# A decoder layer on 8 cores: where ten input tiles are normalised and turned relative to the first GLU blocks

**Profile.** How to read it: one execution, slowest core, us unless ns; L and a number is a source line. 1 busy time by engine, 2 the same in 40 slices (tenths; PEclk the granted TensorE clock), 3 DMA queues, 4 the chain that set the end, 5 groups by cost and what they waited for, 6 DMA issues and landing times.

```text
span 2334.3 us, 34389 instructions; the slowest of 8 cores (2312.0 to 2334.3 us)
## 1 busy us (share of the span) xinstructions
PE 2060.4 (88%) x14076; PEld 1211.0 (52%) x14124; DVE 820.7 (35%) x1761; ACT 437.2 (19%) x899; POOL 89.1 (4%) x171
## 2 busy tenths in 40 slices
PE   1239999479999999999888999999999999999994
PEld 1225565356666566665344566644566654566541
DVE  1341135356665422223687111134111124211088
ACT  1211000235554311110256100000000100010012
POOL 0000000000000000000000000000000000000000
PEclk9999999689999999999999999999999999999997
DMA  8997544576764336336535365523366323443432
GB/s 152 212 197 113 81 83 65 93 119 110 121 111 82 79 66 109 72 73 138 151 126 127 73 146 126 127 55 72 73 113 125 59 51 72 86 82 69 82 117 90
DMA packets 36410, 239.14 MB, mean 102 GB/s; under 512 B 4896, under 2 KB 7872, under 8 KB 8512
## 3 DMA queue, kind: packets, MB, share of 16 engines
q0 software_dynamic: 24944, 171.58, 42.1%
q1 hardware_dynamic: 11312, 65.36, 9.0%
HBM read 388.18 MB, written 25.70 MB: 177 GB/s over the span
## 4 chain that ended last, share of the span: by engine, by line
PE 75%; DVE 10%; DMA 9%; ACT 3%; issue 2%; SPq 0%; DVEq 0%; ACTq 0%; POOL 0%; POOLq 0%
PE ps L509 55%; PE ps L559 9%; DMA ring<-wa 4%; PE ps L654 4%; PE ps L774 3%; DMA modD<-rowsb 2%; DMA ring<-wo 2%; DMA sink<-sinkd 1%; DVE tW L1181 1%; DVE XS L1199 1%; DVE XS L1197 1%; PE ps L610 1%; ACT zt L904 1%; ACT zt L897 1%; PE ps L657 1%
## 5 line engine op out<-in xcount | busy, mean ns | idle before, releaser
L509 PE MATMUL ps<-mergedT,ring 128*128 128x384 bf16 x4224 | 692.3, 327 | 11.4 <-DVE XS L1183 5.7
L509 PEld LDWEIGHTS ps<-mergedT,ring 128*128 128x128 bf16 x4224 | 414.7, 98 | 288.4 <-issue 17.3
L509 PE MATMUL ps<-uT,ring 128*128 128x384 bf16 x1536 | 252.1, 326 | 0.0
L509 PE MATMUL ps<-ring,hT 128*128 128x512 bf16 x1128 | 247.4, 379 | 1.3
L559 PE MATMUL ps<-uT,ring 128*128 128x384 bf16 (+2 forms) x1247 | 215.0, 335 | 12.3 <-DVE uT L1002 12.3
L509 PEld LDWEIGHTS ps<-uT,ring 128*128 128x128 bf16 x1536 | 150.2, 98 | 99.4 <-issue 0.2
L509 PEld LDWEIGHTS ps<-ring,hT 128*128 128x128 bf16 x1152 | 112.7, 98 | 135.7
L559 PEld LDWEIGHTS ps<-uT,ring 128*128 128x128 bf16 x1248 | 122.9, 99 | 104.0 <-issue 20.6
L1256 DVE TENSOR_TENSOR hT<-ps,tA 128x384 bf16<-128x384 f32 x66 | 36.8, 558 | 305.9 <-PE ps L509 299.2
L1256 DVE TENSOR_TENSOR hT<-ps,tB 128x384 bf16<-128x384 f32 x66 | 36.8, 558 | 300.1 <-PE ps L509 300.1
L943 ACT ACTIVATE tA<-ps 128x384 f32<-128x384 f32 x66 | 32.5, 492 | 550.3 <-PE ps L509 550.3
(11 more groups left out here) (180 smaller groups left out, 1912.7 us busy)
## 6 DMA issues: line engine op xcount, KB each, us to landing
ring<-w POOLq DMA_DIRECT2D x78, 1024.0 KB, 9.2
ring<-wa POOLq DMA_DIRECT2D x48, 1024.0 KB, 11.3
ring<-wgt POOLq DMA_DIRECT2D x16, 1024.0 KB, 9.3
xs<-xin SPq DMA_DIRECT2D x10, 1024.0 KB, 15.1
XS<-xin SPq DMA_DIRECT2D x9, 1024.0 KB, 5.0
x1D<-XS SPq DMA_DIRECT2D x9, 1024.0 KB, 4.3
XR<-x1D SPq DMA_DIRECT2D x9, 1024.0 KB, 4.9
y_main<-XR SPq DMA_DIRECT2D x9, 1024.0 KB, 3.9
```

The costliest lines, as they stand in the source:

```text
L509: ins = e.matmul(out, lhsT=lhsT, rhs=rhs, start=(i == 0), stop=(i == len(pairs) - 1))
```

**Timings so far.**

| what | value |
|---|---|
| measured time, median of three (lowest, highest) | 2329.47 us (2326.34, 2379.83) |
| profiled execution, its own time | 2335.79 us |
| span of the slowest core (others from 2312.0) | 2334.3 us |
| TensorE busy over the span | 2060.4 us, 88% |
| TensorE waits for `csT` (silu of the conditioning vector), 0 to 200 us | 41.8 us, once |
| TensorE waits for ada tiles, 0 to 200 us | 51.5 us, 10 times |
| TensorE waits for turned x tiles (`zt`), 0 to 200 us | 27.6 us, 5 times |
| TensorE waits for the modulated `uT`, 0 to 200 us | 12.3 us, 12 times |
| first unbroken run of GLU matmuls begins | 176.08 us |
| DMA share, 0 to 40, 40 to 80, 80 to 110, 110 to 130 us | 0.89, 0.89, 1.00, 1.03 |

**Task.**

```python
def decoder_layer(x, c, pos, attend, conv_prev, w_ada, b_ada, w_in, ...):
    mod = jnp.dot(jax.nn.silu(c), w_ada) + b_ada
    sh1, sc1, g1, sh2, sc2, g2 = jnp.split(mod[:, None, :], 6, axis=-1)
    u = layer_norm(x) * (1 + sc1) + sh1
    proj = jnp.dot(u, w_in)
    q, k, v, glu_a, glu_b, gate_a, gate_b = jnp.split(proj, SPLITS, axis=-1)
    q = rope(q.reshape(B, S, N_Q_HEADS, HEAD_DIM), pos)
    k = rope(k.reshape(B, S, N_KV_HEADS, HEAD_DIM), pos)
    attn, k_state, v_state = attend(q, k, v, sinks)
    glu = glu_a * jax.nn.sigmoid(glu_b)
    conv_in = jnp.concatenate([conv_prev, glu], axis=1)
    conv = jax.nn.silu(layer_norm(causal_depthwise(conv_in, w_dw, b_dw), cn_gain, cn_bias))
    merged = jax.nn.sigmoid(gate_a) * jnp.dot(attn, w_br_attn) + jax.nn.sigmoid(gate_b) * jnp.dot(conv, w_br_conv)
    x = layer_norm(ALPHA * x + g1 * jnp.dot(merged, w_out), ln1_gain, ln1_bias)
    u2 = layer_norm(x) * (1 + sc2) + sh2
    h = jax.nn.silu(jnp.dot(u2, w_ffn_gate)) * jnp.dot(u2, w_ffn_up)
    x = layer_norm(ALPHA * x + g2 * jnp.dot(h, w_ffn_down), ln2_gain, ln2_bias)
```

**Modification.** Four x tiles are turned between the ada tiles (after the 4th, 6th, 8th and 10th); the loads of the others begin when the 12th ada tile has been used. The tiles 4 to 6 are turned after the first column group of two GLU blocks, the tiles 7 to 9 after the first two groups of some. The first four GLU blocks run by column group, the others as before. Scale and shift are applied by column group. `craw` and `bT` have semaphores of their own. `sgt` and `gf` lie in the place of `qT` instead of that of `xs`, so that VectorE waits for the last stores of `gf` before the q projection's rotary step.

```diff
@@ -34,10 +34,20 @@
     out, t = [], 0
     for k in range(16):
         out.append(("ada", k % 2, k // 2))
-        while t < 10 and (t + 1) * 16 <= (k + 1) * 10:
+        if k in (3, 5, 7, 9):
             out.append(("T", t))
             t += 1
     return out
+
+
+def glu_order():
+
+    out = [("glu", 0, 0), ("glu", 1, 0), ("T", 4), ("T", 5), ("T", 6), ("glu", 2, 0), ("glu", 3, 0), ("glu", 0, 1), ("glu", 1, 1),
+           ("T", 7), ("T", 8), ("T", 9), ("glu", 2, 1), ("glu", 3, 1)]
+    return out + [("glu", i, 2) for i in range(4)] + [("glu", i, c) for i in range(4, 8) for c in range(3)]
+
+
+GIDX = {(i, c): k for k, (i, c) in enumerate([x[1:] for x in glu_order() if x[0] == "glu"])}
 
 
 def pieces():
@@ -219,6 +229,7 @@
         ring_in = [landed(f"ring{i}_in") for i in range(NRING)]
         wo_in = [landed(f"wo{i}_in") for i in range(5)]
         dx_in, du_in = landed("dx_in"), landed("du_in")
+        c_in, b_in = landed("c_in"), landed("b_in")
         const_in, ident_in, mask_in, rope_in = landed("const_in"), landed("ident_in"), landed("mask_in"), landed("rope_in")
         state_in, cache_in = landed("state_in"), landed("cache_in")
         xs_in = [landed(f"xs{i}_in") for i in range(2)]
@@ -303,8 +314,8 @@
         cm = place("cm", [128, 3, 384], F32, TM)
         cr = place("cr", [128, 3, 384], F32, TM + 4608)
         xs = [place(f"xs{i}", [128, D], F32, YO + 8192 * i) for i in range(2)]
-        sgt = [place(f"sgt{i}", [128, 416], F32, YO + 1664 * i) for i in range(2)]
-        gf = [place(f"gf{i}", [128, 384], F32, YO + 3328 + 1536 * i) for i in range(2)]
+        sgt = [place(f"sgt{i}", [128, 416], F32, QO + 1664 * i) for i in range(2)]
+        gf = [place(f"gf{i}", [128, 384], F32, QO + 3328 + 1536 * i) for i in range(2)]
         rt = [place(f"rt{i}", [128, 512], F32, YO + 6400 + 2048 * i) for i in range(4)]
         kcT = place("kcT", [128, 2, 16, 128], BF16, YO + 16384)
         vcb = place("vcb", [128, 16, 256], BF16, YO + 24576)
@@ -395,9 +406,11 @@
 
         def sp_program(e):
             sp = Lane(e, None, final)
-            const_in.up(e.dma_start(out=craw[:], in_=cT))
-            const_in.up(e.dma_start(out=bT[:], in_=badaT.rearrange("p (v c) -> p v c", v=4)))
+            c_in.up(e.dma_start(out=craw[:], in_=cT), "all")
+            b_in.up(e.dma_start(out=bT[:], in_=badaT.rearrange("p (v c) -> p v c", v=4)), "all")
             for t in range(10):
+                if t == 4:
+                    sp.wait_ge(pe_done, ("ada", 1, 5))
                 if t >= 2:
                     sp.wait_ge(act_done, ("z", t - 2))
                     sp.wait_ge(xs_in[t % 2], t - 2)
@@ -540,29 +553,37 @@
 
             pe.wait_ge(ident_in, "ident")
             pe.wait_ge(act_done, "silu")
+            def turn_x(t):
+                pe.wait_ge(act_done, ("z", t))
+                turn(("T0", t), zt0[t % 2])
+
             for item in start_order():
                 if item[0] == "ada":
                     ada_cols(item[1], item[2], ALL)
                 else:
-                    pe.wait_ge(act_done, ("z", item[1]))
-                    turn(("T0", item[1]), zt0[item[1] % 2])
-
-            def proj(name, i, chunks, ws):
+                    turn_x(item[1])
+
+            def proj(name, i, chunks, ws, cs=(0, 1, 2)):
                 r = slot(name, i) if i is not None else slot(name)
                 rv = r[:].rearrange("p (k c) -> p k c", c=256)
-                for c, (lo, hi) in enumerate(chunks):
+                for c in cs:
+                    lo, hi = chunks[c]
                     for w in ws:
                         u = (name, i, c, w)
                         p = ps[take(u)]
                         for kc in range(16):
-                            pe.wait_ge(dve_done, ("u", kc))
+                            pe.wait_ge(dve_done, ("u", c, kc))
                             ins = e.matmul(p[:, 0:hi - lo], lhsT=rv[:, kc, w * 128:(w + 1) * 128], rhs=uT[:, kc, lo:hi],
                                            start=(kc == 0), stop=(kc == 15))
                         pe_done.up(ins, u)
 
-            for i8 in range(8):
-                proj("glu", i8, GCH, (1, 0))
-                release("glu", i8)
+            for kind, *a in glu_order():
+                if kind == "T":
+                    turn_x(a[0])
+                else:
+                    proj("glu", a[0], GCH, (1, 0), (a[1],))
+                    if a[1] == 2:
+                        release("glu", a[0])
             proj("k", None, KCH, (0, 1))
             release("k")
             r = slot("v")[:].rearrange("p (k c) -> p k c", c=256)
@@ -793,7 +814,7 @@
                 act.wait_ge(pe_done, u)
                 return ps[bank.get(u, 0)]
 
-            act.wait_ge(const_in, "all")
+            act.wait_ge(c_in, "all")
             act.go(e.activation(out=csT[:].rearrange("p k c -> p (k c)"), in_=craw[:], func=AF.Silu), "silu")
 
             def z0(t):
@@ -804,26 +825,40 @@
                     act.wait_ge(pe_done, ("T0", t - 2))
                 act.go(e.activation(out=zt0[t % 2][:], in_=xs[t % 2][:], func=AF.Identity, bias=nmr0[:, t % 2:t % 2 + 1], scale=rstd0[:, t % 2:t % 2 + 1]), ("z", t))
 
+            def turned0(t):
+                u = ("T0", t, 0)
+                p = psum(u)
+                act.go(e.activation(out=uT[:, 0:8, t * 128:(t + 1) * 128], in_=p[:].bitcast(BF16).rearrange("p (k c) -> p k c", c=128), func=AF.Copy), ("free", u))
+
             z0(0)
             for item in start_order():
                 if item[0] == "T":
                     t = item[1]
-                    if t + 1 < 10:
+                    if t < 3:
                         z0(t + 1)
-                    u = ("T0", t, 0)
-                    p = psum(u)
-                    act.go(e.activation(out=uT[:, 0:8, t * 128:(t + 1) * 128], in_=p[:].bitcast(BF16).rearrange("p (k c) -> p k c", c=128), func=AF.Copy), ("free", u))
-            act_done.note("start")
-
-            for i8 in range(8):
-                for c, (lo, hi) in enumerate(GCH):
-                    u = ("glu", i8, c, 1)
-                    k = 3 * i8 + c
-                    p = psum(u)
-                    if k >= 2:
-                        act.wait_ge(dve_done, ("sgt", k - 2))
-                    act.go(e.activation(out=sgt[k % 2][:, 0:hi - lo], in_=p[:, 0:hi - lo], func=AF.Sigmoid), ("free", u))
-                    act_done.note(("sgt", k))
+                    turned0(t)
+
+            for kind, *a in glu_order():
+                if kind == "T":
+                    t = a[0]
+                    if t not in (6, 9):
+                        z0(t + 1)
+                    turned0(t)
+                    continue
+                i8, c = a
+                lo, hi = GCH[c]
+                k = GIDX[(i8, c)]
+                if (i8, c) in ((0, 0), (0, 1)):
+                    z0(4 if c == 0 else 7)
+                u = ("glu", i8, c, 1)
+                p = psum(u)
+                if k == 0:
+                    act.wait_ge(dve_done, ("nmr", 3))
+                if k >= 2:
+                    act.wait_ge(dve_done, ("sgt", k - 2))
+                act.go(e.activation(out=sgt[k % 2][:, 0:hi - lo], in_=p[:, 0:hi - lo], func=AF.Sigmoid), ("free", u))
+                act_done.note(("sgt", k))
+            act.wait_ge(const_in, "all")
             for t in range(10):
                 u = ("v", t)
                 p = psum(u)
@@ -956,10 +991,9 @@
 
             dve.go(e.memset(onesf[:], 1.0 / 1024))
             dve.go(e.memset(eps_t[:], EPS))
-            dve.wait_ge(const_in, "all")
+            dve.wait_ge(b_in, "all")
             dve.go(e.tensor_scalar(out=bT[:, 1, :], in0=bT[:, 1, :], scalar1=1.0, scalar2=None, op0=ALU.add))
             dve.go(e.tensor_scalar(out=bT[:, 3, :], in0=bT[:, 3, :], scalar1=1.0, scalar2=None, op0=ALU.add), "bT")
-            dve.go(e.tensor_scalar(out=nsink[:], in0=sink[:], scalar1=-1.0, scalar2=None, op0=ALU.mult))
 
             def ada_cols(v, b):
                 u = ("ada", v, b)
@@ -984,41 +1018,72 @@
                 dve.step(e.tensor_scalar(out=nmr0[:, t % 2:t % 2 + 1], in0=mv[:, 0:1], scalar1=rstd0[:, t % 2:t % 2 + 1], scalar2=-1.0,
                                          op0=ALU.mult, op1=ALU.mult), ("nmr", t))
 
+            def modulate(c, kc):
+
+                if kc == 0:
+                    dve.wait_ge(act_done, ("free", ("T0", 3 * c + 3, 0)))
+                lo, hi = KCH[c]
+                hi = min(hi, 1152)
+                x = uT[:, kc, lo:hi]
+                dve.step(e.tensor_scalar(out=x, in0=x, scalar1=mod1[:, 1, kc, 0:1], scalar2=mod1[:, 0, kc, 0:1], op0=ALU.mult, op1=ALU.add), ("u", c, kc))
+                if c == 2:
+                    v = uT[:, kc, 1152:1280].rearrange("p (t s) -> p t s", s=16)
+                    dve.go(e.tensor_tensor(out=v, in0=v, in1=mod1[:, 1, kc, 1:17].unsqueeze(1).to_broadcast([128, 8, 16]), op=ALU.mult))
```

(76 more changed lines are left out.)

**After the run.** The edit hardly moved the run time (+0.31%).

| | before | after |
|---|---|---|
| time, median of 13 executions each | 2333.0 us | 2336.2 us |
| ratio, 95% interval | | 1.0031 (1.0016 to 1.0045) |
| span of the profiled execution, slowest core | 2334.3 us | 2331.4 us |
| last ada tile used, median of the cores | 154.5 us | 128.5 us |
| last GLU product begins, median of the cores | 303.2 us | 304.1 us |

The kernel became slower by 0.31%, some 7 us. The ratio leaves out executions in which the cores of a die ran at a lower clock, so it is not that of the two medians.

The account below looks back on a forecast made before the run. DMA engines bound the kernel up to the GLU stage, TensorE after it. An earlier last ada tile (125 us) plus a longer stretch (179 us) gave 304 us against 304.4 us; forecast 2326 us, range 2312 to 2340 us.

Parts of the forecast that it names:

- two sums that nearly cancel: End of the GLU stage: 125 + 179 = 304 us after the change, against 304.4 us before.
- The sum for the kernel after: Last ada tile used near 125 us, GLU stage ending about 179 us later, at 304 us.
- The 304.4 us: GLU stage's end before: block 0 ends at 192.3 us, then 7 blocks of 16.0 us each.
- its slower case: Ada tiles no faster than one per 7.5 us: last used near 138 us, time about 2341 us.
- the early silu: Ahead of the last ada tile: removes part of 7 to 12 us of dry DMA engines; silu had waited 41.8 us.
- the postponed loads: Ahead of the last ada tile: four x tiles (13.5 us) and two rotary tables (4.2 us) removed.
- the trios: Among GLU blocks: three late x tiles form a serial chain, estimated at 15 us per trio, twice.
- restarts of TensorE: After gaps in the GLU stage: TensorE may restart slowly, 2.7 us at each of two or three restarts.
- the stretch behind the last conditioning tile: From last ada tile to the GLU stage's end: about 179 us after the change, 150 us before.

**Why the prediction was wrong in its sign.**

The prediction worked the end of the GLU stage out as two sums that nearly cancel, 304 us after against 304.4 us before, and then named 2326 us, 3.5 us under the time of before. The time rose by 0.31%, some 7 us. The sum for the kernel after was right (304.1 us measured, the start of the last GLU product in the median of the cores). The step that failed is the comparison. The 304.4 us came from one profiled execution that was a late one: a second trace of the same start has its last GLU product at 300.9 us, so the change ends the stage 3.2 us later and not 0.4 us earlier. And from 0.4 us the prediction leaned on to 3.5 us with no term for it: its sum gives 2329 us (and 2342 us, not 2341, for its slower case).

**The main cause of the outcome.** The change is two changes that work against each other. With the separate semaphores for the conditioning vector and the biases alone, the kernel took 0.9963 of its time before (0.9944 to 0.9982). With all of the change but these semaphores, that is with the new places of the x tiles, it took 1.0071 (1.0048 to 1.0094). Together they measured 1.0031 (1.0016 to 1.0045), the sum of the two. The places cost because the six late x tiles leave a stretch in which TensorE waits for conditioning weights anyway, so that their statistics, normalisation and turns are free, for one in which TensorE has only them to wait for. (With the semaphores alone TensorE waited 29.0 us for normalised tiles ahead of the last conditioning weight tile, more than the 20.0 us after, but the share of the DMA engines was 1.01 over most of that time, so these waits can hardly have held up a weight tile.) From the last conditioning weight tile to the last GLU product TensorE's idle time rose from 12.2 to 30.7 us and its turns of x tiles from 1.7 to 9.6 us; the GLU matmuls stayed (135.4 and 136.1 us). The stretch grew from 148.7 to 175.6 us, 26.9 us. Ahead of it the places save only 142.7 - 128.5 = 14.2 us, from the kernel with the semaphores alone to that with both.

**What the early silu gives.** The prediction put the time in which the DMA engines ran dry, behind the silu's wait for small constants and behind turns of late x tiles, at 7 to 12 us. Alone, the separate semaphores brought the last conditioning tile forward from 154.5 us (151.8 in a second trace of the same start) to 142.7 us, 9 to 12 us. This term was right, and the time followed it (8.6 us).

**What the postponed loads give.** The prediction had 13.5 us for four x tiles and 4.2 us for the rotary tables, 17.7 us. Measured are 14.2 us between the two kernels with their own semaphores, and 15.2 to 17.9 us between those without (136.6 us against 151.8 and 154.5 us). From its own terms the last conditioning tile would begin to be used at 124.4 to 129.4 us; the prediction took 125, and the trace after has 127.5 us in the median of the cores.

**What the trios cost.** The prediction gave 15 us to each group of three late tiles. Between the last matmul of one GLU group and the first of the next the timeline has 152.8 to 167.5 us and 190.0 to 204.4 us, 14.7 and 14.4 us, and the other seven cores have the same within 0.1 us. The mechanism, a serial chain from the GLU product through statistics, a table load and the normalisation, is what the timeline shows; taking the statistics ahead of the products cut the waits for the normalised tiles from 20.0 to some 8.6 us and ended the stage 6 us earlier on the cores that kept their clock. The Trainium skill's page "ScalarE: Activation LUTs" (section "What ACT_TABLE_LOAD costs") states about 1283 ns for a load; the trace agrees, with 1.28 us. It also adds a drain of about 1380 ns to every switch; the trace shows none here, where ScalarE was idle before the load and the activation began 0.01 us after it.

**The clock.** The prediction charged 2.7 us at each of two or three restarts of TensorE. After a gap the matmuls do start at half speed: the granted clock is 0.50 from 160 to 168 us and 1.00 from 175 us on.

```profile
160.00:168.00 8.00, 4.00 (x34) 3.59 (x35) 3.71 (x9) 6.53 (x6) 0.00 (x0) 0.50 0.82 218
168.00:175.00 7.00, 7.00 (x39) 3.70 (x38) 6.41 (x17) 1.80 (x2) 0.00 (x0) 0.92 0.30 121
175.00:190.00 15.00, 15.00 (x92) 8.83 (x91) 4.95 (x13) 6.16 (x7) 0.00 (x0) 1.00 0.05 10
```

These are stretches of the kernel after (us, busy us of TensorE, its weight loads and the other engines, granted clock, DMA share, GB/s). The Trainium skill's page "TensorE: Matmul & The Clock Gate" (section "HAM oscillation — how this bites in real kernels") says that waits between bursts of matmuls throttle the clock again, so that each burst starts cold; the trace agrees, with these rows. But the kernel before started as slowly: on its slowest core the matmuls of its first GLU half group that run back to back start 0.35 us apart until 181.2 us, and 0.16 to 0.18 us apart from there on. (The column of the granted clock reads 1.00 over this stretch, but the first change of clock on record comes only at 181.2 us.) In the GLU matmuls' busy time the difference is 0.7 us (135.4 and 136.1 us), so the term was 5 to 7 us too large. That the sum for the kernel after came out at 304 us is in part luck: the stretch behind the last conditioning tile was put some 2 us too long, and that makes up for the 2.5 us by which the tile came late.

**The other side of the comparison.** The end of the GLU stage before, 304.4 us, was worked out from the rows of one core, the slowest, of one execution. In the trace of the kernel that differs only in where two small tiles lie (ratio 0.9996) the last product begins at 300.9 us in the median of the cores. Against this the kernel after ends the stage 3.2 us later; against the trace of before itself 0.9 us later. Where the expected net is under half a microsecond, this scatter of 2.3 us decides the sign. That the profiled execution was late could be seen: it took 2335.8 us, over the median of 2329.5 us that the prediction started from, and longer than the seven shortest of the thirteen timed executions (2326.3 to 2333.0 us). A forecast of no difference was what the sums bore out.

**What stays open.** The traces show 1 to 3 us of loss at the end of the GLU stage, and the time lost 7 us, with an interval from 3.7 to 10.5 us. The two profiled executions can't show the rest: that of before is a late one, that of after, with 2333.0 us, the third shortest of thirteen. Over all timed executions the median of the eight cores ends at 2320.0 us before (27 executions of a later round) and at 2324.3 us after, 4 us apart and close to the 3.2 us. But the time is that of the slowest core, and which core that is, and by how much, shows in another wait. In the attention of the sample rows VectorE waits, before it writes a piece of the gates (`rowsb`), for the store of an earlier piece to land. In the trace after:

```profile
434.88 0.41 DVE L1200 TENSOR_TENSOR rowsb<-ps,bsl 17x256 f32<-17x256 f32 x1 [4.22 <-DMA modD<-rowsb]
441.52 0.41 DVE L1200 TENSOR_TENSOR rowsb<-ps,bsl 17x256 f32<-17x256 f32 x1 [6.22 <-DMA modD<-rowsb]
```

```profile
453.89 0.41 DVE L1200 TENSOR_TENSOR rowsb<-ps,bsl 17x256 f32<-17x256 f32 x1 [23.25 <-DMA modD<-rowsb]
482.37 0.41 DVE L1200 TENSOR_TENSOR rowsb<-ps,bsl 17x256 f32<-17x256 f32 x1 [8.53 <-DMA modD<-rowsb]
```

The first core waits 10.4 us and ends at 2306.1 us, the first of the eight; the second waits 31.8 us and ends at 2331.4 us, the last. Before, the extremes are 18.5 us (2312.0 us, the first to end) and 32.1 us (2334.3 us, the last). In the median of the cores these waits are 23.1 us before, 21.3 us with only the two small tiles moved and 21.0 us after, so no trace shows that the change moved them; with the late tiles placed singly, or with their statistics taken early, they are 16.6 us. What sets them was not tried, and whether the remaining 4 us of the time lie there is not shown.

**Why a finer mix doesn't rescue it.** With the late tiles placed singly between column groups the kernel came to 0.9990 (0.9974 to 1.0006): faster than the kernel after, but still behind the separate semaphores alone. Of the gain over the kernel after, 3 us lie at the end of the GLU stage. The waits for normalised tiles halved, to 9.9 us, but TensorE then waited 15.5 us for GLU weight tiles instead of 9.1, and the GLU matmuls took 140.8 us instead of 136.1, with a granted clock of 0.83 from 170 to 210 us on the slowest core. Going by column groups, the first 21 us of GLU work need four weight tiles where going by blocks needs two, and the DMA engines are still busy with them until about 168 us. From 170 to 200 us the share of the DMA engines is 0.23 in the kernel after, where all four ring slots are held, and 0.68 in the kernel with the semaphores alone.

```profile
170.00:200.00 30.00, 22.69 (x152) 14.05 (x149) 16.94 (x40) 13.03 (x14) 0.00 (x0) 0.94 0.23 83
```

```profile
170.00:200.00 30.00, 30.00 (x182) 17.67 (x181) 4.76 (x12) 2.60 (x6) 1.69 (x3) 1.00 0.68 115
```

The first row is of the kernel after, the second of the one with the semaphores alone: the second has TensorE busy throughout.

**What to carry to other kernels.**

Ask of work that is to be moved what its engine waits for where it stands now: in this kernel steps that rode along in a wait for DMA cost nothing, and moved behind the wait they were paid in full, with their whole chain through other engines. Time the two halves of a change that starts earlier and interleaves more on their own; here one gains 0.37% and the other loses 0.71%. Where two terms of some 26 us cancel to less than the scatter of the start from one execution to the next (2.3 us here), read the baseline from all cores, hold the profiled execution's time against the others', and lean to neither side.

**What the runs showed of the hardware that was not expected.**

Two cores can run dense matmuls at a granted clock of 0.81 while the two others of the same die keep 1.00. In the profile of the kernel that takes the statistics of the late tiles ahead of the GLU products, cores 0 and 1 made 443 and 444 matmuls from 230 to 320 us, cores 2 and 3 made 548 and 552, and the GLU stage ended some 19 us later on the first two. In the profiles of the other six kernels all eight cores kept 1.00 from 230 to 300 us, in equally dense matmuls. What sets it off was not tried.
